# Computing the attention branch of a hybrid layer's merge inside its RG-LRU rounds, in memory freed by spilling x

## What was changed

- The merge's branch 0 (attention) of all 16 iterations is computed in the rounds, four iterations per round (`pe_early`, `act_early`, `dve_early`): gate in bank 6, branch in bank 7, the result straight into `xT`, which serves as the sum's memory (`msum`). Branch 1 and the Conformer branch are added to it in the merge.
- `xT` is written to DRAM by eight DMAs of SyncE ahead of the rounds, and each chunk is read back after the last product of that chunk. In layer 1 the affine part of LayerNorm is applied first, now on DVE behind the rotary, and no longer by ACT in the merge.
- GpSimd's squares and sums leave the rounds: a^2 is made by ACT, as a second exp of the same tanh with the doubled scale, and all sums of the two directions are made by DVE. GpSimd keeps the taps of the convolution (`pool_taps`) and the weight tiles.
- The gate and branch weights are cut anew: four tiles `fa` (branch 0 of two chunks n) and eight tiles `mb` (branches 1 and 2 of one n), all of 24 x 128 columns.
- The first four modulation steps of layer 1 move from layer 0's rounds to its down projection; their tiles stand between the last up tile and the down tiles.
- The merge's head is ordered anew around branches 1 and 2, with tanhs of the gate between the Silus.

The core of the diff:

```diff
+        names += [(("win", l, 3), 8, 512), (("fa", l, 0), 24, 128), (("fa", l, 1), 24, 128)]
+        names += [(("win", l, 4), 8, 512), (("fa", l, 2), 24, 128), (("fa", l, 3), 24, 128)]
+        names += [(("mb", l, n), 24, 128) for n in range(8)]
         names += [(("out", l, j), 8, 512) for j in range(2)]
         names += [(("up", l, j), 8, 512) for j in range(11)]
+        if l + 1 < DEPTH:
+            names += [(("mod", l + 1, j), 8, 512) for j in range(4)]
...
+    xk_d = nc.dram_tensor("xk", [DEPTH, 8, 128, T], F32, kind="Internal").ap()
...
+    def msum(it):
+        return xT[:, it // 2, tsl(it % 2)]
+
+    def f_its(c):
+        return (4 * c, 4 * c + 2, 4 * c + 1, 4 * c + 3)
...
+    def pe_early(pe, l, it):
+        n, th = it // 2, it % 2
+        wv = pe_weights(pe, ("fa", l, n // 2))
+        o = 12 * (n % 2)
+        ps = pe_bank(pe, ("G", l, it, 0), 6)
+        for kc in range(8):
+            ins = pe.matmul(ps, wv[:, o + kc, :], hT[:, kc, tsl(th)], start=(kc == 0), stop=(kc == 7))
+        ins.then_inc(grp, ("G", l, it, 0))
+        pe.wait_ge(attn_ok, (l, 3, th))
+        ps = pe_bank(pe, ("P", l, it, 0), 7)
+        for kc in range(4):
+            ins = pe.matmul(ps, wv[:, o + 8 + kc, :], attnT[:, kc, tsl(th)], start=(kc == 0), stop=(kc == 3))
+        ins.then_inc(grp, ("P", l, it, 0))
...
     def pe_lru(pe, l):
         pe_local_conv(pe, l, 0)
         for c in range(4):
-            pe_gates(pe, l, c)
+            f = f_its(c)
+            pe_gates(pe, l, c, GATES[0:3])
+            pe_early(pe, l, f[0])
+            pe_gates(pe, l, c, GATES[3:4])
             pe_glu_in(pe, l, c)
+            pe_early(pe, l, f[1])
             if c < 3:
                 pe_local_conv(pe, l, c + 1)
-            if l + 1 < DEPTH:
-                pe_mod(pe, l + 1, c)
+            pe_early(pe, l, f[2])
             if c > 0:
                 pe_conv(pe, l, c - 1)
+            pe_early(pe, l, f[3])
...
     def pe_merge(pe, l):
         pe_conf_sums(pe, l, 0)
-        pe_gate_in(pe, l, 0, two_)
-        pe_branch(pe, l, 0, 0, two_)
+        pe_gate_in(pe, l, 0, 1, two_)
         pe_conf_sums(pe, l, 1)
-        pe_gate_in(pe, l, 1, two_)
-        pe_branch(pe, l, 1, 0, two_)
+        pe_gate_in(pe, l, 1, 1, two_)
+        pe_branch(pe, l, 0, 1, two_)
+        pe_branch(pe, l, 1, 1, two_)
         pe_conv(pe, l, 3, 4)
         pe_conf_sums(pe, l, 2)
-        for it in range(2):
-            pe_branch(pe, l, it, 1, two_)
+        pe_gate_in(pe, l, 0, 2, two_)
+        pe_gate_in(pe, l, 1, 2, two_)
+        pe_gate_in(pe, l, 2, 1, two_)
+        pe_branch(pe, l, 2, 1, two_)
         pe_conf_sums(pe, l, 3)
+        pe_gate_in(pe, l, 3, 1, four)
+        pe_branch(pe, l, 3, 1, four)
         for it in range(2, 4):
-            pe_gate_in(pe, l, it, four)
-            pe_branch(pe, l, it, 0, four)
+            pe_gate_in(pe, l, it, 2, four)
+        for it in range(4, 8):
+            pe_gate_in(pe, l, it, 1, four)
             pe_branch(pe, l, it, 1, four)
...
         for it in range(4):
             pe_branch(pe, l, it, 2, banks.turn8)
-        for it in range(4, 16):
-            pe_gate_in(pe, l, it, banks.turn8)
-            for b in range(3):
+        for it in range(4, 8):
+            pe_gate_in(pe, l, it, 2, banks.turn8)
+            pe_branch(pe, l, it, 2, banks.turn8)
+        for it in range(8, 16):
+            for b in (1, 2):
+                pe_gate_in(pe, l, it, b, banks.turn8)
                 pe_branch(pe, l, it, b, banks.turn8)
...
     def pe_dn(pe, l):
+            if l + 1 < DEPTH and idx < 4:
+                pe_mod(pe, l + 1, idx)
...
     def act_decay(act, l, c):
+        for d in range(2):
+            cl2 = derl[:, l, 8 + d * 4 + c:9 + d * 4 + c]
+            act.activation(Sb[d], Sb[d], AF.Exp, bias=cl2, scale=cl2).then_inc(sq_ok, (l, c, d))
...
     def act_lru(act, l):
         for c in range(4):
-            act_lru_gates(act, l, c)
+            f = f_its(c)
+            act_lru_gates(act, l, c, GATES[0:3])
+            act_early(act, l, c, 0)
+            act_lru_gates(act, l, c, GATES[3:4])
             act_decay(act, l, c)
             act_glu_gate(act, l, c)
+            act_early(act, l, c, 1)
+            act_root(act, l, c)
             if c < 3:
                 act_xl(act, l, c + 1)
-            act_root(act, l, c)
+            act_early(act, l, c, 2)
             if c > 0:
                 act_conv_out(act, l, c - 1)
+            act_early(act, l, c, 3)
...
     def act_merge(act, l):
         for c in range(4):
             act.wait_ge(ln_dve, (l, "c", "norm", c))
             act.activation(confT[:, c, :], cvo[:, c, :], AF.Silu, bias=V(l, "clb", c, 1),
                            scale=V(l, "clg", c, 1)).then_inc(conf_ok, (l, c))
+            if c < 3:
+                act_gate(act, l, 5 + c, 1)
...
     def dve_attn(dve, l):
+        if l > 0:
+            for c in range(8):
+                dve.wait_ge(h_ok, (l, 0, c, 1))
+                dve.tensor_scalar(xT[:, c, :], xT[:, c, :], V(l - 1, "l2g", c, 1), ALU.mult, V(l - 1, "l2b", c, 1),
+                                  ALU.add).then_inc(x_ok, (l, c))
...
+    def dve_early(dve, l, c, i):
+        it = f_its(c)[i]
+        dve.wait_ge(st_x, (l, 7))
+        dve.wait_ge(grp, ("P", l, it, 0))
+        dve.wait_ge(by_act, ("G", l, it, 0))
+        dve.scalar_tensor_tensor(msum(it), fg(it, i), 1.0, PG(("P", l, it, 0)), ALU.add, ALU.mult).then_inc(by_dve, ("P", l, it, 0))
...
     def dve_lru(dve, l):
         for c in range(4):
             dve_input(dve, l, c)
+            dve_early(dve, l, c, 0)
             dve_glu(dve, l, c)
+            dve_early(dve, l, c, 1)
+            dve_scan(dve, l, c, 0)
             if c < 3:
                 dve_xlb(dve, l, c + 1)
-            dve_scans(dve, l, c)
-        dve.tensor_tensor(lruT[:, 3, :], Ib[1][0], Ib[1][1], ALU.add).then_inc(lru_last, l)
+            dve_early(dve, l, c, 2)
+            dve_scan(dve, l, c, 1)
+            dve_early(dve, l, c, 3)
+            dve_lru_out(dve, l, c)
...
     def dve_residual(dve, l, kind, gcol, n, th):
-        elif l > 0:
-            dve.wait_ge(xn_ok, (l - 1, "2", n))
+        else:
+            dve.wait_ge(x_in[n], l)
...
     def pool_lru(pool, l):
         pool_use(pool, ("win", l, 3))
         pool_taps(pool, l, 0)
         pool_taps(pool, l, 1)
+        pool_use(pool, ("fa", l, 0))
+        pool_use(pool, ("fa", l, 1))
+        pool_taps(pool, l, 2)
         pool_use(pool, ("win", l, 4))
         pool_taps(pool, l, 3)
+        pool_use(pool, ("fa", l, 2))
+        pool_use(pool, ("fa", l, 3))
...
+            for n in range(8):
+                if l > 0:
+                    sp.wait_ge(x_ok, (l, n))
+                sp.dma_start(xk_d[l, n], xT[:, n, :]).then_inc(st_x, (l, n))
...
+            for n in range(8):
+                sp.wait_ge(by_dve, ("P", l, 2 * n + 1, 2))
+                sp.dma_start(xT[:, n, :], xk_d[l, n]).then_inc(x_in[n], l)
```

249 lines of the change are left out of this document (115 added, 134 removed).

## The computation

```python
h = x * (1 + scale1) + shift1
proj = h @ w_in                                   # q, k, v | rglru-in | glu-in
attn = windowed_attention(q, k, v, context, sink) # 512 wide
lru  = bi_rglru(dwconv4(xb), h0)                  # 512 wide, both directions
#   per direction: r, i = sigmoid(gates); a = exp(-8 * softplus(-lambda) * r)
#   b = sqrt(1 - a^2) * (i * x);  h_t = a_t * h_(t-1) + b_t
conv = silu(layer_norm(dwconv31(a * sigmoid(g)))) # 512 wide
branches = [attn, lru, conv]
gates = sigmoid(h @ w_merge + b_merge)            # 3 x 1024
y = sum(gates[b] * (branches[b] @ w_branch[b]) for b in range(3)) @ w_out
x = layer_norm(alpha * x + gate1 * y)
x = layer_norm(alpha * x + gate2 * conv_ffn(x * (1 + scale2) + shift2))
```

## Baseline

| what | value |
|---|---|
| median of three runs | 1407.3 us (1403.34 to 1558.75) |
| profiled execution, span of the slowest core (the page has no other time of it) | 1405.4 us |
| spans of the eight cores in it | 1394.4 to 1405.4 us |
| PE busy | 1208.6 us, 86% |
| DVE busy | 827.6 us, 59% |
| ACT busy | 696.5 us, 50% |
| GpSimd (POOL) busy | 262.9 us, 19% |
| DMA | 117.82 MB, mean 84 GB/s |

### Its profile

One profiled execution on the slowest core, in us unless ns is written; L12 is line 12 of the kernel. 1 busy time (PEld: TensorE's weight loads), 2 busy tenths in 40 slices (PEclk: granted clock), 3 DMA queues, 4 the chain that ended last, 5 costly groups with the idle time before them and its releaser, 6 DMA issues.

```text
span 1405.4 us, 18977 instructions; the slowest of 8 cores (1394.4 to 1405.4 us)
## 1 busy us (share of the span) xinstructions
PE 1208.6 (86%) x6578; PEld 544.8 (39%) x6578; DVE 827.6 (59%) x1129; ACT 696.5 (50%) x844; POOL 262.9 (19%) x269
## 2 busy tenths in 40 slices
PE   4298976868999799999997986759999979999994
PEld 3143322323444244444443332224344434444443
DVE  2074757747444788883277565884544488886144
ACT  2327746635224766443363674665442676544253
POOL 1330022400000023331014002340000003333000
PEclk8599987989999899999999998799999989999997
DMA  9998635352345335442058861331435514653002
GB/s 207 157 118 143 111 61 99 82 104 46 68 86 102 60 62 101 94 79 42 0 105 112 136 113 21 81 74 28 79 68 98 93 24 95 118 102 52 11 1 120
DMA packets 63437, 117.82 MB, mean 84 GB/s; under 512 B 11184, under 2 KB 46448, under 8 KB 59504
## 3 DMA queue, kind: packets, MB, share of 16 engines
q0 software_dynamic: 46480, 95.10, 40.5%
q1 hardware_dynamic: 16864, 21.50, 5.5%
HBM read 196.01 MB, written 6.32 MB: 144 GB/s over the span
## 4 chain that ended last, share of the span: by engine, by line
PE 69%; DVE 11%; issue 8%; ACT 6%; DMA 4%; SPq 1%; POOL 0%; DVEq 0%; ACTq 0%; POOLq 0%
PE ps L144 68%; ACT sb_arena L150 4%; DVE sb_xT L153 3%; DVE sb_arena L153 2%; DMA sb_wsl<-w_in_ext 2%; DMA sb_arena<-x 2%; SPq L177 1%; DVE sb_arena L165 1%; ACT L150 1%; PE ps L147 1%; DVE sb_arena L171 1%; DVE sb_arena L159 1%; DVE sb_xT L159 1%; DVE sb_arena L168 1%; ACT sb_confT L150 1%
## 5 line engine op out<-in xcount | busy, mean ns | idle before, releaser
L144 PE MATMUL ps<-sb_hT,sb_wsl 128*128 128x512 bf16 x2752 | 628.3, 390 | 25.4 <-DMA sb_wsl<-w_in_ext 13.3
L144 PEld LDWEIGHTS ps<-sb_hT,sb_wsl 128*128 128x128 bf16 x2752 | 274.1, 100 | 377.4 <-issue 73.3
L159 DVE SCALAR_TENSOR_TENSOR sb_arena<-ps,sb_vecs,sb_arena 128x1020 f32<-128x1020 f32 x176 | 220.1, 1273 | 48.1 <-ACT sb_arena L150 48.1
L150 ACT ACTIVATE sb_arena<-ps,sb_vecs 128x1024 f32<-128x1024 f32 x104 | 123.6, 1190 | 151.6 <-PE ps L144 69.9
L159 DVE SCALAR_TENSOR_TENSOR sb_arena<-sb_arena,ps 128x512 f32<-128x512 f32 x96 | 65.4, 685 | 134.0 <-PE ps L144 133.9
L144 PE MATMUL ps<-sb_arena 128*128 128x512 bf16 (+7 forms) x608 | 124.2, 338 | 20.3 <-ACT sb_arena L150 15.3
L150 ACT ACTIVATE sb_arena<-ps,sb_hbm 128x512 f32<-128x512 f32 x96 | 65.6, 688 | 150.5 <-PE ps L144 150.3
L150 ACT ACTIVATE sb_arena<-ps 128x512 f32<-128x512 f32 (+4 forms) x140 | 88.0, 647 | 103.5 <-PE ps L144 93.9
L150 ACT ACTIVATE sb_arena<-sb_xT 128x512 bf16<-128x512 f32 x128 | 73.1, 621 | 129.0 <-DVE sb_xT L159 122.7
L177 POOL DMA_DIRECT2D sb_wsl<-wts x71 | 39.3, 553 | 486.5 <-PE ps L144 485.1
L159 DVE SCALAR_TENSOR_TENSOR sb_xT<-ps,sb_der,sb_xT 128x512 f32<-128x512 f32 x64 | 47.6, 749 | 121.7 <-PE ps L144 121.7
(11 more groups left out here) (109 smaller groups left out, 1307.4 us busy)
## 6 DMA issues: line engine op xcount, KB each, us to landing
sb_wsl<-wts POOLq DMA_DIRECT2D x30, 1024.0 KB, 8.7
sb_wsl<-w_mod POOLq DMA_DIRECT2D x24, 1024.0 KB, 11.4
sb_wsl<-wts POOLq DMA_DIRECT2D x16, 768.0 KB, 7.3
sb_upad<-sb_confT SPq DMA_DIRECT2D x128, 71.3 KB, 2.1
sb_wsl<-wts POOLq DMA_DIRECT2D x16, 384.0 KB, 6.6
sb_arena<-wts POOLq DMA_DIRECT2D x8, 704.0 KB, 11.3
sb_wsl<-wts POOLq DMA_DIRECT2D x8, 704.0 KB, 6.4
sb_arena<-x SPq DMA_DIRECT2D x8, 512.0 KB, 17.7
```

What stands on the lines that cost most here:

```text
L144: return Ins(self.e and self.e.matmul(out, lhsT, rhs, start=start, stop=stop))
L150: return Ins(self.e and self.e.activation(out=out, in_=in_, func=func, **kw))
L159: return Ins(self.e and self.e.scalar_tensor_tensor(out=out, in0=in0, scalar=scalar, in1=in1, op0=op0, op1=op1))
```

## A guess before measuring

PE bounds the merge's body; in the rounds waits run through PE, ACT and DVE. Terms 7.9 + 14.1 - 2.2 - 1.8 - 82.9 + 3.8 = -61.1: span 1344.3, plus 1.9 is 1346.2 us; range 1333 to 1366.

## Timing with the edit

Faster: a run takes 4.5% less time than it did.

The changed kernel takes 1342.3 us (median of four runs, 1338.94 to 1464.44); the kernel before took 1405.3 us on the same chip. The ratio is 0.955 (95% interval 0.952 to 0.957): 63 us less. The profiled execution spans 1338.2 us on its slowest core. Medians are over all runs of a kernel, ratios and their intervals only over those in which no four cores ran at a lower clock than the others; in the last experiment cores 0 to 3 did so in every run, the kernel before included, so that only cores 4 to 7 are compared there.

What follows compares the result with a forecast made beforehand.

Steps and rivals of the forecast that it cites:

- Body: Merge's body: 192 matmuls fewer at 0.216 us each, 41.45 us less per layer, 82.9 in all.
- Rounds: Four RG-LRU rounds per layer, bound by PE after the change: 104.9 and 103.7 us, +7.9 and +14.1.
- The placing: Each engine's order laid out in the rounds at full clock: 22.9 + 24.3 + 24.3 + 27.4 = 98.9 us.
- The slow start: First round's gates and GLU run slowly behind the idle: 4.1 us in layer 0, some 2.9 in layer 1.
- the taps' 1.9 us: Two tap computations on GpSimd among the rounds can block DVE; half taken, 1.9 us per layer (ends 0 and 3.8).
- with 3.6 us to spare: In a round, DVE's cast ends at 20.7 us, and the next gates wait for PE's own work until 24.3.
- the prediction's own signs of being wrong: In the profile after: a gap before every round's gates, PE waiting for early groups' banks, or x's DMA ending a wait.
- The gap case: Rival: path to the cast 7 us longer, inner rounds gap some 3.6 us, clock falls; 1387 us, chance 0.12.
- Idle ahead of the merge: PE's idle behind the last scans, before the merge begins, shrinks from 14.3 us to 4.8.
- Head: Merge's head, with the Conformer norm's chain: 39.3 us, -2.2 and -1.8 (ends +3 and -5).
- Down projection: Four modulation steps of 0.94 us move in: +3.8 us; no wait for down tile 4, 5 us if late.
- DMA and the affine pass: Spill and re-read of x taken as 0; layer 1's affine pass on DVE hidden in 17.1 us of idle.

Runs made afterwards that it cites:

- the last experiment: Changed kernel with gates ahead of the norm's sums, one gate group ahead of the last convolution, its transfers split between SyncE and GpSimd: 1327.4 us, slowest of cores 4 to 7.

## Afterwards

### Why the prediction held, and where its terms were off

**Body.** 192 matmuls fewer at 0.216 us; forecast -41.45 us per layer, measured -43.6 and -43.0. Of the 2 us more, 1.6 are the clock at the body's start: its first sixteen matmuls took 5.21 us before and take 3.61 now. The 256 that are left run at 0.216 us each throughout (55.3).

**Rounds.** Forecast 104.9 and 103.7 us, measured 100.6 and 101.1. The placing itself was within 0.3 us for the three rounds behind the first (24.3, 24.3, 27.4 against 24.4, 24.6, 27.5). The excess was in two additions. The slow start was put at 4.1 and 2.9 us by the matmuls of the kernel before; the first round shows 1.3 and 1.7 (24.2 and 24.6 against 22.9). Much of this is which core was read. By the same count the eight cores of the kernel before have 1.7 to 4.1 us in layer 0, and the prediction's core is the highest; those of the changed kernel have 1.3 to 3.0 in both layers, and the profiled core is the lowest in layer 0. That the clock also rises sooner because PE has work between the gates is possible, and not shown. And the taps' 1.9 us were charged to the path; they block DVE (1.87 us for three columns), but the only sign of it on PE is 0.16 us.

**The step that was wrong though the time was right.** The forecast took the cast as what DVE owes PE, "with 3.6 us to spare". The cast has 3.5. But DVE also owes PE the bank of the last early group, behind the second scan, and that has nothing to spare; by the forecast's own numbers it had 1.5 (25.8 against 24.3 + 3.0), of which the taps take the rest. It is one of the prediction's own signs of being wrong, a wait for an early group's bank, and it is there, if only for 0.16 us. The runs with more casts showed it, at a price of 9 us where up to 3 was expected. The gap case was therefore nearer than its text made it: without the taps the first wait needs 1.5 us more on DVE, with them none, and a gap of 3.6 us some 4 to 5, not 7. That only the taps stood in that place was luck.

**Idle ahead of the merge.** Forecast 4.8 us, measured 4.2; round 0's wait of 2.06 was forecast.

**Head.** Forecast 39.3 in both, measured 39.7 and 40.9. On this core all of the 1.2 us between the layers is the clock behind the idle of 4.2 us: layer 1's first four sums take 1.87 us and the eight gates behind them 3.62, layer 0's 1.02 and 3.51, and the next sums 1.37 against 1.13. It is not a matter of the layer: over the eight cores the head takes 39.3 to 41.0 us in layer 0 and 39.3 to 40.9 in layer 1.

**Down projection.** Forecast +3.8 with no wait. The wait for down tile 4 came, 1.6 us on the profiled core, with about as much again lost to the slower matmuls behind it. The tile took 9.5 us from issue to use, where the term went by 7.3, a median of tiles in another stage. What made this one later was not tried.

**DMA and the affine pass.** No wait for x on DVE or SyncE, and the run without the transfers is no faster: 0, as taken, though the modulation tiles do land later. **GpSimd.** Squares and sums moved back cost nothing, so their move is not part of the gain; alone, on the kernel before, it is worth 12 us.

**The sum and the range.** The sum came out 6.1 us above the profiled span (1344.3 against 1338.2): 6.9 from the rounds and 3.7 from the bodies, less 2.0 in the heads and 3 for the late tile, with 0.5 left open. That it is off by 6 and not by 11 is owed to the last two, which point the other way. In the range the head's ends are swapped: its text allows 3 us more and 5 less in each layer, and the range takes 6 off and adds 10 (and its upper terms add up to 1365, not 1366). Put right it is 1329 to 1361, and the result lies inside either.

### What to carry to other kernels

When matmuls are moved beside a chain of small operations, the gain is their time in the place that they leave, and the cost is read by placing every engine's order against PE's; do it for each thing that PE waits for, the banks of the moved groups too, since the tightest of them sets the spare time. An idle that is filled often only uncovers the next late event: look up what else is due there (here 16 transfers in a row on one queue) before counting it as gain. Issuing transfers earlier or from two engines moved the issue by more than the landing, in both experiments that tried it. And read a stage on all cores before taking a term from one of them: the first round differs by 1.7 us between cores of one execution that do the same work.
